# A gated-linear-attention layer on eight cores: one warming matmul, other orders for the first four pairs, and one square moved

**Trace summary.** How to read it: one execution, slowest core, us unless ns; L and a number is a source line. 1 busy time by engine, 2 the same in 40 slices (tenths; PEclk the granted TensorE clock), 3 DMA queues, 4 the chain that set the end, 5 groups by cost and what they waited for, 6 DMA issues and landing times.

```text
span 476.8 us, 7137 instructions; the slowest of 8 cores (472.3 to 476.8 us)
## 1 busy us (share of the span) xinstructions
PE 464.3 (97%) x2794; PEld 411.7 (86%) x2794; DVE 257.0 (54%) x384; ACT 259.0 (54%) x461; POOL 143.3 (30%) x81
## 2 busy tenths in 40 slices
PE   9999999989999999999999999999999999999995
PEld 8888989877999999889898889898989888888894
DVE  3858999787999997753413322205473211113445
ACT  4678889786777777567101422166362222254464
POOL 3000000002111112495400244274648456672400
PEclk9999999999999999999999999999999999999999
DMA  8998889963566222611000332822543332333004
GB/s 237 328 305 257 246 256 267 299 248 142 221 221 222 88 89 77 238 44 46 0 1 1 88 89 51 292 88 60 186 175 95 115 90 89 88 95 120 7 1 176
DMA packets 14449, 68.45 MB, mean 144 GB/s; under 512 B 1616, under 2 KB 2256, under 8 KB 10192
## 3 DMA queue, kind: packets, MB, share of 16 engines
q1 hardware_dynamic: 14416, 68.00, 44.6%
HBM read 63.80 MB, written 4.19 MB: 143 GB/s over the span
## 4 chain that ended last, share of the span: by engine, by line
PE 80%; DMA 8%; ACT 5%; DVE 3%; issue 2%; SPq 2%; DVEq 0%; ACTq 0%
PE bank L539 25%; PE bank L541 25%; PE bank L540 25%; DMA x_raw<-x_pre_dram 6%; DMA w_raw<-w_tiles_dram 2%; PE bank L609 1%; DVE cum L1363 1%; ACT squares L900 1%; PE bank L729 1%; PE bank L589 1%; ACT XH L887 1%; PE bank L598 1%; DVE XTL L1281 1%; ACT k_sb L887 0%; ACT own_squares L939 0%
## 5 line engine op out<-in xcount | busy, mean ns | idle before, releaser
L481 POOL TENSOR_TENSOR WL<-w_raw,WH 128x1024 fp32r<-128x1024 f32 x38 | 93.3, 2463 | 215.4 <-ACT WH L887 215.4
L539 PE MATMUL bank<-NH,WH 128*128 128x512 f32 (+2 forms) x240 | 80.8, 337 | 0.0
L541 PE MATMUL bank<-NH,WL 128*128 128x512 f32 (+2 forms) x240 | 80.2, 334 | 0.0
L540 PE MATMUL bank<-NL,WH 128*128 128x512 f32 (+2 forms) x240 | 80.2, 334 | 0.0
L539 PE MATMUL bank<-KAH,XTH 128*128 128x272 f32 x224 | 65.2, 291 | 0.7 <-DVE XTL L1281 0.7
L540 PE MATMUL bank<-KAL,XTH 128*128 128x272 f32 x224 | 64.8, 289 | 0.0
L541 PE MATMUL bank<-KAH,XTL 128*128 128x272 f32 x224 | 64.7, 289 | 0.0
L887 ACT ACTIVATE WH<-w_raw 128x1024 fp32r<-128x1024 f32 x38 | 39.6, 1055 | 33.3 <-DMA w_raw<-w_tiles_dram 33.3
L541 PEld LDWEIGHTS bank<-NH,WL 128*128 128x128 f32 x240 | 45.3, 189 | 5.0
L539 PEld LDWEIGHTS bank<-NH,WH 128*128 128x128 f32 x240 | 45.2, 188 | 5.1 <-issue 0.3
L540 PEld LDWEIGHTS bank<-NL,WH 128*128 128x128 f32 x240 | 45.3, 189 | 4.9
(11 more groups left out here) (175 smaller groups left out, 967.1 us busy)
## 6 DMA issues: line engine op xcount, KB each, us to landing
w_raw<-w_tiles_dram SPq DMA_DIRECT2D x38, 512.0 KB, 3.5
x_raw<-x_pre_dram SPq DMA_DIRECT2D x14, 1024.0 KB, 6.9
xt_raw<-xt_pre_dram SPq DMA_DIRECT2D x12, 1024.0 KB, 8.0
xo<-x_own_dram SPq DMA_DIRECT2D x2, 1028.0 KB, 12.3
xt_raw<-xt_first_dram SPq DMA_DIRECT2D x4, 512.0 KB, 14.1
own_tok<-x_tok_dram SPq DMA_DIRECT2D x2, 1024.0 KB, 10.4
ple_kept<-ple_first SPq DMA_DIRECT2D x1, 2048.0 KB, 18.2
wv_raw<-w_v_dram SPq DMA_DIRECT2D x1, 2048.0 KB, 13.2
```

Of the source, the lines that this page charges most:

```text
L481: pool.tensor_tensor(out_ap, raw_ap, hi_ap.bitcast(F32), ALU.subtract).then_inc(done, 1)
L539: nc.tensor.matmul(out_ap, hi, rhs_hi, start=start, stop=False)
L540: nc.tensor.matmul(out_ap, hi, rhs_lo, start=False, stop=False)
L541: return nc.tensor.matmul(out_ap, lo, rhs_hi, start=False, stop=stop)
```

**Timings so far.**

- time, median of 3 (lowest to highest): 477.79 us (477.7 to 478.22)
- the profiled execution: its time; span of its slowest core: 478.6 us; 476.8 us
- spans of its 8 cores: 472.3 to 476.8 us
- mean granted TensorE clock of the cores: 0.996 to 0.999
- busy, of the span: PE (TensorE), PEld (its weight loads): 464.3 us (97%), 411.7 us (86%)
- busy, of the span: DVE (VectorE), ACT (ScalarE), POOL (GpSimd): 257.0 us (54%), 259.0 us (54%), 143.3 us (30%)
- warming matmuls, first start; busy: 1.03 us; 8.04 us
- the 48 embedding products, first start: 8.82 us
- first keys product of pair 0, start: 19.83 us
- first and second turn of pair 0's decay inputs, start: 29.17 us, 29.63 us
- first square of pair 0's plain tokens, start: 25.27 us, after 3.79 us of waiting for their load
- idle of PE, 0 to 28 us; 28 to 40; 40 to 64; 64 to 68; 68 to 90; 90 to 100: 1.03; 1.48; 0.01; 0.43; 0; 2.47 us
- the last PE instruction ends before: 472 us

**Reference program.**

```python
def reference(x, p, norm_w, w_in, w_alpha_up, b_alpha, gla_norm_w, conv_w, conv_b,
              w_out, w_ple, w_ple_gate, b_ple_gate, final_norm_w):
    # x (1, 4096, 1024), p (1, 1, 4096, 256), all float32
    n = _rmsnorm(x, norm_w[0])
    z = n @ w_in[0]
    q, k, v, g_gla, a_low, cb, cc, cu, g_conv = jnp.split(z, idx, axis=-1)
    log_a = jax.nn.log_sigmoid(a_low @ w_alpha_up[0] + b_alpha[0]) / GATE_TAU
    # 4 heads, chunks of 64 tokens; cum sums log_a within a chunk
    #   k_dec = k * exp(cum_end - cum), d_state = k_dec^T v, gamma = exp(cum_end)
    #   S = gamma * S + d_state, and every token of a chunk reads S at its chunk's end
    o_gla = _rmsnorm(_gla_chunked(qh, kh, vh, log_a), gla_norm_w[0])
    y_gla = o_gla * jax.nn.silu(g_gla)
    y_conv = cb * _causal_depthwise_conv(cc * cu, conv_w[0], conv_b[0]) * jax.nn.silu(g_conv)
    h = x + jnp.concatenate([y_gla, y_conv], axis=-1) @ w_out[0]
    gate = jax.nn.sigmoid(h @ w_ple_gate[0] + b_ple_gate[0])
    h = h + gate * (p[0] @ w_ple[0])
    return _rmsnorm(h, final_norm_w)
```

**Modification.** One matmul instead of 22 is issued ahead of the embedding products. Pair 0's plain tokens come in two loads, one for each tile. For pairs 0 and 1 the copies of the decay inputs (`first_small`) come ahead of those of the keys (`first_keys_out`), and the turns wait for the small ones alone. GpSimd makes the high half of pair 1's plain tokens, which ScalarE made. The lists of TensorE, ScalarE and VectorE for pairs 0 to 3 have other orders. The last square of the core's own tokens and the logarithm and root behind it move from the end of pair 5's list to pair 6's, behind its `keys_out` and `a_high`.

```diff
-WARM_UP = 22
+WARM_UP = 1
+SMALL_FIRST = 2
...
-            sp.dma_start(x_raw[0][:], x_pre[0]).then_inc(zero_loaded, 16)
+            for t in range(2):
+                sp.dma_start(x_raw[0][:, t], x_pre[0, :, t]).then_inc(zero_loaded[t], 16)
...
+            pool.wait_ge(x_loaded[1], 16)
+            for t in range(2):
+                pool.tensor_copy(XH[1][:, t], x_raw[1][:, t]).then_inc(x_hi1, 1)
...
+                if c < SMALL_FIRST:
+                    pe.wait_ge(small_out, 2 * c + 2)
                 for t in range(2):
 
-                    wait_read(pe, f"k{c}{t}")
+                    if c >= SMALL_FIRST:
+                        wait_read(pe, f"k{c}{t}")
                     mm = nc.tensor.transpose(bank[0:UP, t * P:t * P + P], a_rep[:, t], ident[:])
...
             logits(0)
             keys(1, 1, (1,))
             keys(2, 0)
+            keys(2, 1, (0,))
             turn_decay(0)
-            keys(2, 1, (0,))
+            keys(2, 1, (1,))
             turn_a(1)
-            keys(2, 1, (1,))
+            outer(0, 0, (0, 1))
             logits(1)
-            outer(0, 0, (0, 1))
             outer(0, 1, (0, 1)).then_inc(m_used, 1)
+            keys(3, 0)
+            turn_a(2)
             turn_decay(1)
-            keys(3, 0, (0,))
-            turn_a(2)
-            keys(3, 0, (1,))
+            keys(3, 1, (0,))
             logits(2)
-            keys(3, 1)
+            keys(3, 1, (1,))
             outer(1, 0, (0, 1))
+            outer(1, 1, (0,))
             turn_decay(2)
-            outer(1, 1, (0,))
             turn_a(3)
             outer(1, 1, (1,)).then_inc(m_used, 1)
             logits(3)
...
+            def first_small(c, t):
+                bank = wait_filled(act, f"k{c}{t}")
+                act.wait_ge(x_rstd, 2 * c + 2)
+                if c == 0 and t == 0:
+                    act.wait_ge(memsets, 6)
+                if c > 0:
+                    wait_filled(act, f"aT{c - 1}")
+                copy(a_rep[:, t].rearrange("p (i r) -> p i r", r=32)[:, :, 0:RANK],
+                     bank[:, QK:KA].unsqueeze(1).broadcast_to([P, 3, RANK]), scale=rstd[c % 2][:, t:t + 1]).then_inc(small_out, 1)
+            def first_keys_out(c, t):
+                name = f"k{c}{t}"
+                act.wait_ge(x_rstd, 2 * c + 2)
+                act.wait_ge(small_out, 2 * c + t + 1)
+                last_read(copy(k_sb[c % 2][:, t], ps[USES[name][0]][:, 0:QK], scale=rvar[c % 2][:, t:t + 1]), name)
...
+            act.wait_ge(up_loaded, 16)
+            copy(wup[:], up_raw[0:UP]).then_inc(up_hi, 1)
             x_square(0, 0)
             x_square(0, 1)
             x_norm(0)
-            keys_out(0, 0)
-            keys_out(0, 1)
-            act.wait_ge(up_loaded, 16)
-            copy(wup[:], up_raw[0:UP]).then_inc(up_hi, 1)
+            first_small(0, 0)
+            first_small(0, 1)
+            first_keys_out(0, 0)
+            first_keys_out(0, 1)
             a_high(0)
+            xt_high(2)
             x_high(0, 0)
-            xt_high(2)
+            x_high(0, 1)
+            log_sigmoid(0)
             x_square(1, 0)
-            log_sigmoid(0)
+            decay(0)
             x_square(1, 1)
-            decay(0)
             x_norm(1)
-            keys_out(1, 0)
-            keys_out(1, 1)
-            x_high(0, 1)
+            first_small(1, 0)
+            first_small(1, 1)
+            first_keys_out(1, 0)
+            first_keys_out(1, 1)
             a_high(1)
             xt_high(3)
             x_square(2, 0)
+            x_square(2, 1)
             log_sigmoid(1)
-            x_square(2, 1)
             x_norm(2)
-            decay(1)
             keys_out(2, 0)
             keys_out(2, 1)
+            decay(1)
             a_high(2)
-            x_high(1, 0)
+            xt_high(4)
             x_square(3, 0)
-            x_high(1, 1)
             log_sigmoid(2)
             x_square(3, 1)
             decay(2)
             x_norm(3)
             keys_out(3, 0)
             keys_out(3, 1)
+            a_high(3)
             x_high(2, 0)
-            a_high(3)
-            xt_high(4)
             x_square(4, 0)
+            log_sigmoid(3)
             x_square(4, 1)
-            log_sigmoid(3)
+            decay(3)
             x_high(2, 1)
-            decay(3)
             x_norm(4)
             keys_out(4, 0)
             for p in range(FIRST_FULL + 1, NPRE):
...
+                if p == STAT_PERIOD:
+                    own_square(3)
+                    own_norm()
...
-                if p == STAT_PERIOD - 1:
-                    own_square(3)
-                    own_norm()
...
+                if p == 1:
+                    dve.wait_ge(x_hi1, t + 1)
+                else:
+                    dve.wait_ge(x_hi, 2 * p + t + (1 if p == 0 else -1))
...
             tt(wup[32:64], up_raw[32:64], wup[32:64].bitcast(F32), ALU.subtract).then_inc(up_lo, 1)
+            xt_high(2, 0)
             a_low(0)
-            xt_high(2, 0)
             xt_low(2, 0)
             logit_parts(0)
             xt_low(2, 1)
...
             x_low(0, 0)
             decayed_keys(0)
             split_keys(0)
+            xt_high(3, 0)
             a_low(1)
+            x_low(0, 1)
             logit_parts(1)
-            x_low(0, 1)
-            xt_high(3, 0)
-            scans(1)
             xt_low(3, 0)
             xt_low(3, 1)
+            scans(1)
+            x_low(1, 0)
             decayed_keys(1)
+            a_low(2)
             split_keys(1)
-            a_low(2)
+            logit_parts(2)
+            x_low(1, 1)
+            scans(2)
             xt_high(4, 0)
-            logit_parts(2)
-            x_low(1, 0)
-            scans(2)
-            x_low(1, 1)
             xt_low(4, 0)
             decayed_keys(2)
-            split_keys(2)
             a_low(3)
             xt_low(4, 1)
             logit_parts(3)
+            split_keys(2)
             xt_high(5, 0)
+            scans(3)
             x_low(2, 0)
-            scans(3)
             xt_low(5, 0)
             x_low(2, 1)
```

More of the change, by code:

```diff
@@ L276, in build @@
         own_loaded = [sem(f"own_loaded{half}") for half in range(2)]
-        wv_loaded, res_loaded, ple_loaded, zero_loaded = (sem(f"{n}_loaded") for n in ("wv", "res", "ple", "zero"))
+        wv_loaded, res_loaded, ple_loaded = (sem(f"{n}_loaded") for n in ("wv", "res", "ple"))
+        zero_loaded = [sem(f"zero_loaded{t}") for t in range(2)]
         pw_loaded = [[sem(f"pw_loaded{i}{j}") for j in range(2)] for i in range(PLE_K)]
@@ L288, in build @@
         xt_hi0, xt_hi1, xt_lo = sem("xt_hi0"), sem("xt_hi1"), sem("xt_lo")
-        x_hi, x_lo = sem("x_hi"), sem("x_lo")
+        x_hi, x_hi1, x_lo, small_out = sem("x_hi"), sem("x_hi1"), sem("x_lo"), sem("small_out")
         x_sq, x_ln, x_rstd, m_used, aT_hi = (sem(n) for n in ("x_sq", "x_ln", "x_rstd", "m_used", "aT_hi"))
@@ L898, in x_square @@
                 if p == 0:
-                    act.wait_ge(zero_loaded, 16)
+                    act.wait_ge(zero_loaded[t], 16)
                 nc.scalar.activation(squares[:], x_raw[p % 4][:, t], ACT.Square, accum_out=ssq[:, t:t + 1]).then_inc(x_sq, 1)
@@ L1313, in x_low @@
             def x_low(p, t):
-                dve.wait_ge(x_hi, 2 * p + t + 1)
+                if p == 1:
+                    dve.wait_ge(x_hi1, t + 1)
+                else:
+                    dve.wait_ge(x_hi, 2 * p + t + (1 if p == 0 else -1))
                 tt(XL[p % 4][:, t], x_raw[p % 4][:, t], XH[p % 2][:, t].bitcast(F32), ALU.subtract).then_inc(x_lo, 1)
```

**Effect.** Run time stayed within half a per cent, up by 0.18%.

| | before | after |
|---|---|---|
| median of the runs side by side | 478.01 us | 478.81 us |
| ratio to before, 95% interval | | 1.0018 (1.001 to 1.0026) |
| the profiled execution: its time; spans of the 8 cores | 478.6 us; 472.3 to 476.8 us | 478.4 us; 474.2 to 476.6 us |

The change made the kernel slower by 0.18%, about 0.9 us; a gain of 1.5 us was forecast (477.8 to 476.3 us). A few runs of either kernel were disturbed, with cores at a lower granted clock; ratios and averages leave them out.

What follows compares the result with a forecast made beforehand. The prediction took TensorE, busy 97% of the span, to bound the kernel. It summed 477.8 + 2.0 (half clock) - 1.5 (early waits) - 0.4 (wait at 64 to 68 us) - 1.6 (moved square) = 476.3 us, range 474.7 to 478.1.

Steps and rivals of the forecast that it cites:

- 40 to 64 us is full of matmuls, and no order changes their sum: Pairs' products on TensorE at 40 to 64 us: no idle time there, so the new orders neither gain nor lose.
- can't start before 8.82 us for their loads: Embedding products on TensorE: their loads hold the start until 8.82 us, even with one warming matmul.
- the half clock: Embedding products: 3 to 5 us of them run at 1.2 instead of 2.4 GHz, ending 1.5 to 2.5 us later, say 2.0.
- the waits behind the embedding products: TensorE's waits of 0.2 us (pair 0's decay inputs), 0.7 (a low half), 0.5 (decays) go: 1.5 us with launch time.
- The wait of 0.4 us for decays at 64 to 68 us: TensorE at 64 to 68 us: this wait takes up most of the 0.5 us delay left at 40 us.
- The moved square: ScalarE's last own square, logarithm and root go behind pair 6's second copy; TensorE's 1.7 us wait nearly vanishes, gaining 1.6 us.
- TensorE hardly waits after 100 us: TensorE after 100 us: almost no waits, so the moved square's gain of 1.6 us lasts to the end.

**Why the prediction was wrong.**

The main cause: the new lists for pairs 0 to 3, TensorE's above all, opened 2.8 us of waits in a stretch where TensorE had waited 0.4 us. From the middle of pair 2's first tile of keys to the turn of pair 4's decays the same products took 44.5 us before and 47.5 us after, on all eight cores. In TensorE's new list the decay logits of pair 1 stand behind the first half of pair 0's outer products, the turn of pair 2's decay inputs behind all of the first tile's keys of pair 3, and the turn of pair 1's decays behind those keys and that turn. With TensorE's list alone put back, the kernel took 476.4 us (ratio to before 0.997) where the changed one took 478.81 us (1.0018); with the lists of all three engines back it took 475.71 us (0.9961). With ScalarE's and VectorE's old lists beside TensorE's new one it took 482.89 us (1.0108). So TensorE's new list costs 2.3 us with the others' new lists and 7.0 us with their old ones.

How an order can cost time is read on the two engines beside it. The Trainium skill, "Perfetto Trace Analysis", section "Tensor Engine Instruction (MATMUL, LD_WEIGHTS)", calls ScalarE's and VectorE's queues "strict FIFO"; the trace here agrees in the gaps below. ScalarE after, core 7, from its timeline (the idle time before, and what ended it, in brackets; L909 squares, L1006 and L1008 make the decays' logarithm, L915 begins the norm, L896 copies):

```profile
42.99 0.19 ACT L909 ACTIVATION_READ_ACCUMULATOR squares<-x_raw 128x1 f32 x1
44.50 0.64 ACT L1006 ACTIVATE loga<-loga 128x512 f32<-128x512 f32 x1 [1.33 <-DVE loga L1314]
45.17 0.63 ACT L1008 ACTIVATE loga<-loga 128x512 f32<-128x512 f32 x1
45.71 0.28 ACT L915 ACTIVATE ln_x<-ssq,eps 128x2 f32<-128x2 f32 x1
...
46.81 0.29 ACT L896 ACTIVATE a_rep<-bank,rstd 128x48 f32<-128x48 f32 x1
```

It had pair 2's squares at 43.2 us and could have gone on to the norm and pair 2's copies. It stood 1.33 us for pair 1's logits, which lay behind 2.9 us of outer products on TensorE. Those copies free the bank that TensorE needs next (L545 is a product, L598 the turn of the decay inputs):

```profile
47.16 0.39 PE L545 MATMUL bank<-KAH,XTH 128*128 128x272 f32 x1 [1.38 <-ACT a_rep L896]
...
59.91 0.28 PE L598 MATMUL bank<-ident,a_rep 128*96 128x128 f32 x1 [0.67 <-ACT a_rep L896]
```

Next in ScalarE's list stands the high half of pair 2's turned decay inputs, and for their turn it stood 1.91 us, where it had been 1.59 us before:

```profile
50.76 0.38 ACT L896 ACTIVATE aT<-bank 96x256 fp32r<-96x256 f32 x1 [1.91 <-PE bank L598]
```

VectorE shows another displaced piece. It stood 1.90 us for the turn of pair 1's decays, with the low half of pair 2's decay inputs (51.85) and the parts of its logits (53.49) behind it:

```profile
51.13 0.69 DVE L1311 TENSOR_TENSOR KD<-k_sb,bank 128x512 f32<-128x512 f32 x1 [1.90 <-PE bank L618]
51.85 0.42 DVE L1311 TENSOR_TENSOR aT<-bank,aT 32x256 fp32r<-32x256 f32 x1
52.30 0.43 DVE L1431 CAST KDH<-KD 128x512 fp32r<-128x512 f32 x1
...
53.49 0.69 DVE L1377 TENSOR_SCALAR z_min<-bank 128x512 f32<-128x512 f32 x1
```

From there on pair 2's and pair 3's decays are late. With pair 1's logits alone moved ahead of the outer products, the changed kernel took 477.95 us, so they carry about 0.9 us of the 2.3 to 2.7. The rest belongs to the other pieces of the list. The gaps above point to the turn of pair 2's decay inputs and to the turn of pair 1's decays, but neither was moved alone: which of them costs how much is not shown.

Step by step:

- "40 to 64 us is full of matmuls, and no order changes their sum." This is the step that failed. The sum of the products does stay; but that TensorE was full there was the work of its order, not a property of the stretch. From 40 to 64 us on core 7 its idle time went from 0.01 us to 2.4 us. Between pair 0's first outer product and the turn of pair 4's decays 38.3 us became 41.8 us, on cores 7 and 3 alike. The forecast put this term at nothing; it measured 2.7 us in the kernel's time.
- The embedding products "can't start before 8.82 us for their loads". Wrong. With one warming matmul they started at 6.19 us on core 7; 22 of them had kept them waiting. So the half clock cost 1.6 us there, and 2.0 us on the average core, as forecast, but the earlier start paid for it: the products ended 1.0 us sooner on core 7 and 0.3 us on the average core, not 2.0 later.
- The late start, the split load and the earlier small copies were to take away the waits behind the embedding products. Partly: pair 0's waits for decays and decay inputs went on core 7, but the wait for a low half of pair 2 grew from 0.7 to 1.0 us, since the subtraction it waits for ran beside GpSimd's cast (below). That early waits swallow what comes before them was right in kind, and fits gains as well as losses: with 22 warming matmuls put back in the changed kernel, the ratio was 1.0018 both times. The wait of 0.4 us for decays at 64 to 68 us, which was to take up the rest of the delay, was still there with the three lists put back. The wrong terms of this part cancelled against each other, which was luck.
- The moved square was to give 1.6 us. Right in its mechanism, too large in its size. Alone it gave 1.05 us by the ratio (476.61 us). The time is that of the slowest core: the 1.73 us wait stood on five of eight cores, and without it others come close to being the slowest. It also did not hold that TensorE hardly waits after 100 us: core 7 still stood 1.2 us for the decay inputs of the next pair, at 112 us before and at 110 us with the square moved.
- The other parts, taken together (split load, small copies first, the cast on GpSimd, one warming matmul), are worth about 0.8 us: 0.9961 with the three lists back against 0.9978 for the moved square alone. The two intervals overlap (0.9949 to 0.9974 and 0.9969 to 0.9987), so this is not firm, and which of them gives it, no run tells.

In sum, by the ratios: moved square -1.05, other parts -0.8, new lists +2.7. That these make +0.9 us follows from how they are taken and proves nothing more. The forecast had -1.6 for the square, +0.1 for the other parts (2.0 - 1.5 - 0.4) and nothing for the lists.

**What to carry to other kernels.**

When an engine is full over a stretch, its list there is no free choice: a small instruction that feeds another engine's in-order list must be costed by what stands behind it on that engine. Before moving one back, find on each other engine the entry that waits for it and what it holds up; before moving all engines' lists at once, move the bounding engine's alone. Lists that fit each other also cover for each other: here TensorE's new list cost 2.3 us with the others' new lists and 7.0 us with their old ones, so a loss should be traced to a list with its partners in both orders. And where filler work runs right up to the first real work, that is no proof that loads bound the real work: look whether the filler itself ends last.

**What the runs showed of the hardware.**

With a single warming matmul the first eight embedding products on core 7 started 0.43 us apart (6.19 to 9.74 us) and the later ones 0.23 us. In the kernel before, the change of pace came near 7 us, 6 us after the first warming matmul; after, it came near 9.7 us, 3.6 us after the first product. It differs from core to core in one execution: after, 7 to 13 products ran at the slow pace. In both kernels the granted clock read 1.00 throughout. A granted clock of 1.00 was thus no sign that these products ran at full speed.

GpSimd's cast of pair 1's plain tokens and a VectorE subtraction delay each other. After, on core 7, GpSimd casts two tiles from 30.92 to 32.94 us, and VectorE's subtraction beside them takes 2.01 us; the median of all 28 of its kind is 1.22 us. GpSimd's and VectorE's timelines:

```profile
30.92 2.02 POOL L509 CAST XH<-x_raw 128x1024 fp32r<-128x1024 f32 x2 [18.57 <-DMA x_raw<-x_pre_dram]
```

```profile
32.01 2.01 DVE L1311 TENSOR_TENSOR XTL<-xt_raw,XTH 128x1024 fp32r<-128x1024 f32 x1
```

The same pair of rows stands at 2.10 us on core 3, and at 1.86 us on core 7 with TensorE's list back. Elsewhere GpSimd pays: on core 7 with 22 warming matmuls the subtraction, wholly inside the casts, took 1.27 us and the two casts 3.02 us, where they had taken 2.02 us above. Over the eight cores of the changed kernel the subtraction took 1.60 to 2.10 us and the casts 2.02 to 2.71. The kernel with the cast back on ScalarE was not run, so what this costs the whole is open; the low half is the one that TensorE waited 1.0 us for on core 7, until 34.07 us, and 0.4 to 0.9 us on the others.
